# A sparse-attention decoder block on eight cores: new durations in the planner of the attention stage, and gate blocks read out later

## The chip, the cores and the metric

The kernel runs on the 8 cores of one Trainium2 chip. Each core runs the same program on its own rows and does not talk to the others. The metric is the device time in microseconds of the slowest core, as the median of several runs.

Five engines matter here, each with an instruction stream of its own that it works through in order: TensorE (PE, matrix products into PSUM banks), ScalarE (ACT, functions of PSUM or SBUF data), VectorE (DVE, elementwise work and reductions), GpSimd (POOL, used here only to issue the weight loads) and SyncE (SP, used here only to issue the other DMA transfers). They meet at semaphores.

## The reference

One decoder layer for x of shape (4, 2048, 2048):

```python
h = rmsnorm(x);  proj = h @ w_in                      # 10320 columns
q, k, v, q_i, k_i, w_i, u_b, v_b, g_a, g_b = split(proj)
score = sum_h w_i[t,h] * relu(q_i[t,h] . k_i[s])      # 16 indexer heads of 64, causal
sel   = top_k(score, 256)                             # per query
out_a = softmax(q.k_sel * scale + t5_bias) v_sel      # 8 heads of 128
out_b = gelu(u_b) * (W_spatial @ rmsnorm(gelu(v_b)) + b)
merged = sigmoid(g_a) * (out_a @ w_proj_a) + sigmoid(g_b) * (out_b @ w_proj_b)
x = x + merged @ w_out
x = x + (silu(h2 @ w_gate) * (h2 @ w_up)) @ w_down,  h2 = rmsnorm(x)
```

## The kernel before

Two cores share one batch element. Each owns 8 of the 16 blocks of 128 query rows and computes keys and values for all 16. The kernel has three parts: stage 0 (normed x, keys, values, indexer keys, bias tables), attention, and the rest (gMLP branch, projections, merge, FFN), which is nearly all dense matmul.

**Attention, per tile of 128 own queries** (k = 7 down to 0; tile k sees 2k+2 key blocks). PE computes indexer scores (`score`, L1190: 64-row matmuls, two heads at once) into two PSUM banks; ACT, seldom DVE, applies relu and weight (L1321, L1500); PE sums the heads with 32-column matmuls (`sum`, L1202), and the sum is copied out as `acc` (L1327). The 256th largest score is found on DVE by 16 halvings of an interval (`halve`: L1522 compares and counts a whole row, L1524 and L1525 move the midpoint; each needs the one before), then `mask` (L1533) writes a 0/1 row. PE turns it (`turn`, L1212), and DVE multiplies the near bias window MW by it (`near`, L1546). MW, 768 KB, is loaded by SP from a DRAM table before each tile (`mw_load`, L1724), as soon as the tile before has used it up. Then for each head and group of up to four key blocks: `qk` (PE L1221, four narrow matmuls), exp on ACT (L1341), mask and bias multiply on DVE (L1558, L1562), `pv` (PE L1235, four narrow matmuls onto the values). At most three groups are between `qk` and `pv`. After three heads DVE normalises (L1572, L1573), and `otr` (L1244, L1346) turns the tile's result.

**The fill.** PE would wait often in this chain, so dense projections are put between: q of 16 blocks, the indexer queries, and 64 gate units. A unit is 16 matmuls of 128x512 (L1131) into bank 0 or 1 and is placed four matmuls at a time (a fill step). When a gate unit is complete, ACT reads it with a tanh (L1373) into a staging place GST, and SP stores that, 256 KB, to DRAM (`gate_store`, L1728). While the first half of the indexer queries is still in use there is one such place (place 0); after that there are four others, used in turn. The read waits for the store that used the place before. Four gate units use one block of weights; when the fourth is complete, POOL issues two DMAs of 512 KB for a later block (L1673).

**What sets the order.** The order of all these steps is made by a planner, class `Attention`, before the program is built. It keeps one clock per engine. `run` books a cost on an engine; each step has a cost formula in it. `lay_out` goes round: it places bisection steps while DVE's clock is at most 1.5 ahead of PE's, then the first piece of work (sum, turn, pv, otr, score, qk) that its clocks call ready; if none is ready, it places a fill step. All engines then follow this one list, each taking the steps that are its own. `Fill.unit` makes the steps of a unit; `gate_place` and `store` give a gate its place and its store. What is left of the fill after the last tile runs densely, then the rest begins.

## Time and profile before

| | |
|---|---|
| device time, median of 3 runs | 2130.93 us (2128.73 to 2204.06) |
| profiled execution, device time | 2134.15 us |
| its span on the slowest core (core 3) | 2132.6 us |
| spans of the other cores | 2116.5 to 2128.0 us |
| PE busy | 2047.6 us, 96% of the span |
| DVE, ACT busy | 711.3 us, 602.1 us |
| attention stage on core 3 | about 333 to 803 us |

Busy time of PE is the union of its matmuls with their pipeline ends, so a gap in it is a true wait. The granted clock is the share of full speed that TensorE's clock gate let through; 1.00 is 2.4 GHz, and the lower of its two levels is 1.2 GHz. Lines of the form "A <- B" say who waited, and what ended the wait. All rows quoted are of core 3, where not said otherwise.

### The profile page before, as it was taken

How to read it: one execution, taken by the hardware profiler on the slowest of the kernel's cores; microseconds unless marked ns; L12 is line 12 of the kernel's file. 1: busy time of each engine (PE TensorE's matmuls, PEld its weight loads, DVE VectorE, ACT ScalarE, POOL GpSimd, SP SyncE). 2: the span in 40 equal slices, each digit the busy share in tenths (PEclk: the TensorE clock that was granted, in tenths of full speed). 3: DMA queues.
4: the chain of work that ended last, by engine and by line, in shares of the span. 5: the costliest groups of instructions: out<-in, count | busy, mean ns of one | idle time of the engine just before them, and what ended most of it. 6: DMA issues, size and time to landing. Idle time of an engine off the chain costs nothing.

```text
span 2132.6 us, 31777 instructions; the slowest of 8 cores (2116.5 to 2132.6 us)
## 1 busy us (share of the span) xinstructions
PE 2047.6 (96%) x12102; PEld 1067.1 (50%) x12102; DVE 711.3 (33%) x1327; ACT 602.1 (28%) x1058; POOL 129.9 (6%) x249
## 2 busy tenths in 40 slices
PE   4999999998999899999999799999999999999999
PEld 3894443344454444844478544444444444444444
DVE  2523213888878770037632501111021111000112
ACT  3634555887776541320000500000000000000000
POOL 0000000100000000000000000000000000000000
PEclk9999999999999999999999999999999999999999
DMA  8650358663343446835995244444344444444554
GB/s 218 184 90 13 59 105 135 99 90 81 75 104 86 110 118 154 194 60 122 254 235 114 48 79 79 71 72 75 75 78 75 85 72 73 78 79 79 109 114 114
DMA packets 77060, 221.53 MB, mean 104 GB/s; under 512 B 15024, under 2 KB 17712, under 8 KB 72560
## 3 DMA queue, kind: packets, MB, share of 16 engines
q0 software_dynamic: 35280, 137.33, 38.2%
q1 hardware_dynamic: 41632, 82.16, 11.9%
q8 instruction: 101, 1.65, 0.3%
q14 instruction: 47, 0.39, 0.1%
HBM read 328.20 MB, written 29.88 MB: 168 GB/s over the span
## 4 chain that ended last, share of the span: by engine, by line
PE 82%; DVE 8%; DMA 5%; issue 3%; ACT 2%; DVEq 0%; POOL 0%; ACTq 0%; SPq 0%; POOLq 0%
PE ps L1131 62%; PE ps L1142 14%; DVE arena L1522 3%; DMA arena<-w_in 2%; PE ps L1190 1%; DMA gscr<-arena 1%; DVE arena L1558 1%; PE ps L1235 1%; PE ps L1163 1%; PE ps L1202 1%; DMA arena<-escr 1%; DMA arena<-w_out 1%; PE ps L1221 1%; DVE arena L1418 1%; ACT arena L1281 1%
## 5 line engine op out<-in xcount | busy, mean ns | idle before, releaser
L1131 PE MATMUL ps<-arena 128*128 128x512 bf16 (+2 forms) x8256 | 1567.8, 348 | 7.2 <-DMA arena<-w_in 3.1
L1131 PEld LDWEIGHTS ps<-arena 128*128 128x128 bf16 (+1 forms) x8256 | 797.2, 98 | 687.3 <-issue 40.9
L1142 PE MATMUL ps<-arena 128*128 128x512 bf16 x1408 | 304.2, 379 | 2.0 <-DVE arena L1642 2.0
L1395 ACT ACTIVATE arena<-ps 128x512 f32<-128x512 f32 x88 | 52.6, 598 | 688.9 <-PE ps L1131 688.9
L1642 DVE TENSOR_TENSOR arena<-ps,arena 128x512 bf16<-128x512 f32 x88 | 60.8, 691 | 540.2 <-PE ps L1131 540.2
L1142 PEld LDWEIGHTS ps<-arena 128*128 128x128 bf16 x1408 | 137.6, 98 | 168.6 <-issue 3.0
L1522 DVE TENSOR_SCALAR_CACHE_REDUCE arena<-arena 128x2048 bf16<-128x2048 f32 (+6 forms) x112 | 172.7, 1542 | 5.9 <-DVE arena L1525 0.3
L1321 ACT ACTIVATE arena<-ps,arena 128x512 bf16<-128x512 f32 (+1 forms) x271 | 159.2, 658 | 37.0 <-PE ps L1190 35.8
L1649 DVE TENSOR_TENSOR arena<-arena,ps 128x512 f32<-128x512 f32 x64 | 44.0, 687 | 262.1 <-PE ps L1142 262.1
L1281 ACT ACTIVATE arena<-arena 128x2048 bf16<-128x2048 f32 x24 | 45.8, 1906 | 232.3 <-DVE arena L1636 223.1
L1341 ACT ACTIVATE arena<-ps,arena 128x512 bf16<-128x512 f32 (+1 forms) x160 | 95.9, 656 | 42.8 <-PE ps L1221 42.6
L1673 POOL DMA_DIRECT2D arena<-w_in x96 | 51.0, 538 | 846.5 <-PE ps L1131 771.1
L1462 DVE SCALAR_TENSOR_TENSOR arena<-ps,arena 128x512 bf16<-128x512 f32 (+1 forms) x52 | 39.0, 750 | 110.0 <-ACT arena L1302 109.5
L1418 DVE SCALAR_TENSOR_TENSOR arena<-arena 128x2048 bf16<-128x2048 f32 x24 | 56.3, 2347 | 44.5 <-ACT arena L1283 33.3
L1235 PE MATMUL ps<-arena 128*128 128x129 bf16 x576 | 52.0, 220 | 19.6 <-DVE arena L1562 12.2
L1373 ACT ACTIVATE arena<-ps 128x512 f32<-128x512 f32 x64 | 38.8, 606 | 93.5 <-PE ps L1131 83.0
L1163 PE MATMUL ps<-arena 128*128 128x128 bf16 x384 | 27.2, 226 | 39.3 <-DVE arena L1418 37.4
L1190 PE MATMUL ps<-arena 64*128 64x512 bf16 (+1 forms) x304 | 54.8, 370 | 6.0 <-ACT arena L1321 3.5
L1235 PEld LDWEIGHTS ps<-arena 128*128 128x128 bf16 x576 | 36.0, 97 | 47.9 <-issue 41.5
L1221 PE MATMUL ps<-arena 128*128 128x128 bf16 x576 | 50.5, 221 | 4.1 <-ACT arena L1321 3.2
L1636 DVE SCALAR_TENSOR_TENSOR arena<-ps,arena 128x256 f32<-128x256 f32 x64 | 26.5, 423 | 70.9 <-PE ps L1131 70.9
L1558 DVE TENSOR_TENSOR arena<-arena 128x512 bf16<-128x512 bf16 (+2 forms) x128 | 43.3, 358 | 19.1 <-ACT arena L1341 13.1
(105 smaller groups left out, 797.3 us busy)
## 6 DMA issues: line engine op xcount, KB each, us to landing
arena<-w_in POOLq DMA_DIRECT2D x96, 512.0 KB, 8.7
arena<-w_gate POOLq DMA_DIRECT2D x44, 512.0 KB, 7.1
arena<-w_up POOLq DMA_DIRECT2D x44, 512.0 KB, 6.4
arena<-x_perm SPq DMA_DIRECT2D x16, 1024.0 KB, 6.6
gscr<-arena SPq DMA_DIRECT2D x64, 256.0 KB, 3.1
arena<-gscr SPq DMA_DIRECT2D x64, 256.0 KB, 8.8
arena<-w_down POOLq DMA_DIRECT2D x16, 1024.0 KB, 7.5
arena<-x_perm SPq DMA_DIRECT2D x32, 256.0 KB, 15.3
```

Of the source, the lines that this page charges most:

```text
L1131: ins = e.matmul(out, lhs(c), rhs(c), start=(c == 0), stop=(c == u.mms - 1))
L1142: ins = e.matmul(psb[tt], aT[:, f0 + c, tt * 128:(tt + 1) * 128], slot[:, c, :], start=(f0 + c == 0), stop=(f0 + c == 21))
L1190: ins = e.matmul(psb[w.bank[i]][:, 0:wc], qiT[k // 4][64 * a:64 * a + 64, 8 * (k % 4) + g, :], kiT2[64 * a:64 * a + 64, c0:c0 + wc], start ...
L1221: ins = e.matmul(psb[w.bank][:, (j - g0) * 128:(j - g0 + 1) * 128], kT[j // 8][:, h, (j % 8) * 128:(j % 8 + 1) * 128], qT[:, h, k * 128:(k ...
L1235: ins = e.matmul(psb[w.bank][:, hh * 130:hh * 130 + 129], PT[w.n % 3][:, (j - g0) * 128:(j - g0 + 1) * 128], V[:, j, h, 0:129], start=(j = ...
L1281: link(e.activation(out=xn, in_=xb, func=AF.Square, accum_out=sc[:, 0:1]))
L1321: e.activation(out=Rt[slots[i]][:, 0:wc], in_=psb[w.bank[i]][:, 0:wc], func=AF.Relu, scale=absw[:, x:x + 1]).then_inc(SEM['relu_a'])
L1341: e.activation(out=PT[w.n % 3][:, 0:wg], in_=psb[w.bank][:, 0:wg], func=AF.Exp, scale=SCALE, bias=csm[:, 4 + h:5 + h]).then_inc(SEM['ex'])
L1418: e.scalar_tensor_tensor(out=xn, in0=xb, scalar=sc[:, 2:3], in1=GB, op0=ALU.mult, op1=ALU.mult).then_inc(SEM['n_xn'])
L1522: link(e.tensor_scalar(out=m01[:, 0:Sk], in0=acc[k % 2][:, 0:Sk], scalar1=cMid, scalar2=None, op0=ALU.is_ge, op1=ALU.add, accum_out=cCnt))
L1558: ins = e.tensor_tensor(out=pv, in0=pv, in1=mT[:, g0:fa1, :], op=ALU.mult)
L1642: e.tensor_tensor(out=aT[:, 2 * (f2 % 11) + cc, n * 512:(n + 1) * 512], in0=psb[u.bank], in1=sg[cc * 2 + n], op=ALU.mult).then_inc(SEM['u'])
```

## The change

There are two parts.

First, cost formulas in the planner. A score piece costs PE 0.05 + ... instead of 0.08 + ...; its relu on ACT 0.22 + 0.40 instead of 0.26 + 0.43 (for 512 columns); a sum 0.08 + 0.25 instead of 0.25 + 0.25; `qk` and `pv` 0.07 per key block instead of 0.1; exp 0.23 + ... instead of 0.26 + ...; `turn` 0.08 instead of 0.06 per block, `otr` 0.6 instead of 0.5. On DVE a halving costs 0.92 + Sk/960 instead of 0.75 + Sk/960, `bound` 0.2 more. A fill step costs PE 0.08 more when the step before it was not a fill step.

Second, a gate unit that is complete is no longer read out at once. It is held (`hold`). `read_gates`, called once per round of `lay_out`, places the read when the planner's clocks say that the unit is complete and that the staging place's last store has landed (3.8 after its read, by the planner) to within 0.3 of ACT's clock. If the fill wants the unit's bank before that, `bank_wanted` places the read first. The instructions themselves, their number and sizes are the same, and so are the waits on semaphores; their order changes.

```diff
@@ -56,6 +56,7 @@
         self.last_unit = {}
         self.next_block = 0
         self.at = {}
+        self.gates = None
 
     def add(self, kind, *p, **f):
         self.steps.append(Step(kind, p, **f))
@@ -173,8 +174,11 @@
             o.use(blk)
             if i0 == 0:
                 b = o.take()
+                if o.gates:
+                    o.gates.bank_wanted(b)
                 r = o.up('normed_unit') - 1 if kind in NORMED else 0
-                box['u'] = Unit(kind, o.n, b, o.bank_open[b], blk, p, r, o.cnt[kind], mms)
+                held = len(o.gates.held) if kind == 'gate' else 0
+                box['u'] = Unit(kind, o.n, b, o.bank_open[b], blk, p, r, o.cnt[kind] + held, mms)
                 o.n += 1
             u = box['u']
             o.steps.append(Step('mm', p, u, i0, i1))
@@ -183,14 +187,14 @@
                 if kind in NORMED:
                     o.add('square', u=u)
                     self.defer(6, lambda: normed(o, u))
+                elif kind == 'gate':
+                    o.gates.hold(u)
                 else:
-                    if kind == 'gate':
-                        o.gate_place(u)
                     o.add('out', u=u)
                     o.opens(u.bank, out_sem(u))
                     if kind == 'pb':
                         o.up('pb')
-                if after:
+                if after and kind != 'gate':
                     after(u)
         for i0 in range(0, mms, step):
             i1 = min(mms, i0 + step)
@@ -393,12 +397,17 @@
         self.mw_n = 0
         self.mw_k = None
         self.c_done = set()
+        self.dense = False
+        self.held = []
+        self.store_t = [0.0] * 5
 
     LAT = 0.2
 
     def run(self, eng, cost, ready=0.0):
         t = max(self.t[eng], ready + self.LAT) + cost
         self.t[eng] = t
+        if eng == 'PE':
+            self.dense = False
         return t
 
     def choose(self, ready, act, dve, lean=1.0):
@@ -435,10 +444,10 @@
             self.fill_upto('qi0')
         banks = self.open_bank(2)
         tiles = TILES_OF[jb][2 * half:2 * half + 2]
-        ready = self.run('PE', 0.08 + 0.25 * wc / 512, max(self.pool[b] for b in banks))
+        ready = self.run('PE', 0.05 + 0.25 * wc / 512, max(self.pool[b] for b in banks))
         evs, frees = [], [o.bank_open[b] for b in banks]
         for i, b in enumerate(banks):
-            ev, t = self.choose(ready, 0.26 + 0.43 * wc / 512, 0.21 + 0.54 * wc / 512,
+            ev, t = self.choose(ready, 0.22 + 0.40 * wc / 512, 0.21 + 0.54 * wc / 512,
                                 0.0 if self.bis_k not in self.done_x else RELU_LEAN)
             evs.append(ev)
             self.pool[b] = t
@@ -471,7 +480,7 @@
             ready = self.relu_t[nb]
         b = self.sum_bank
         free = o.bank_open[b]
-        t = self.run('PE', 0.25 + 0.25 * wc / 512, ready)
+        t = self.run('PE', 0.08 + 0.25 * wc / 512, ready)
         ev = ''
         if jb == 3:
             ev, t = self.choose(t, 0.6 * wc / 512, 0.69 * wc / 512, 0.5)
@@ -498,7 +507,7 @@
             if k not in self.done_x:
                 return False
             o.add('bound', k, *o.at['acc', k])
-            self.run('DVE', 0.15 + Sk / 960.0 + 0.9, self.acc_t[k])
+            self.run('DVE', 0.35 + Sk / 960.0 + 0.9, self.acc_t[k])
             self.bis = list(range(NIT + 1))
             return True
         if self.bis[0] == 0 and k < 7 and (k + 1) not in self.turned:
@@ -506,7 +515,7 @@
         it = self.bis.pop(0)
         if it < NIT:
             o.add('halve', k, it, o.cnt['mtr'])
-            self.run('DVE', 0.75 + Sk / 960.0, self.turned.get(k + 1, 0.0))
+            self.run('DVE', 0.92 + Sk / 960.0, self.turned.get(k + 1, 0.0))
         else:
             o.add('mask', k)
             self.masked[k] = self.run('DVE', 0.45 + Sk / 1920.0)
@@ -531,7 +540,7 @@
         k, j0, j1 = self.turn_left.pop(0)
         b = self.open_bank()[0]
         free = o.bank_open[b]
-        t = self.run('PE', 0.06 * (j1 - j0), max(self.masked[k], self.pool[b]))
+        t = self.run('PE', 0.08 * (j1 - j0), max(self.masked[k], self.pool[b]))
         ev, t = self.choose(t, 0.2 + 0.1 * (j1 - j0), 0.15 + 0.067 * (j1 - j0), 0.0)
         self.pool[b] = t
         o.opens(b, 'mT_' + ev)
@@ -574,8 +583,8 @@
         n = self.n_pair + self.qk_at
         b = self.open_bank()[0]
         free = o.bank_open[b]
-        t = self.run('PE', 0.1 * (g1 - g0), self.pool[b])
-        t = self.run('ACT', 0.26 + 0.107 * (g1 - g0), max(t, self.pt_t[n % 3]))
+        t = self.run('PE', 0.07 * (g1 - g0), self.pool[b])
+        t = self.run('ACT', 0.23 + 0.107 * (g1 - g0), max(t, self.pt_t[n % 3]))
         self.pool[b] = t
         o.opens(b, 'ex')
         jw0 = max(0, 2 * k - 1)
@@ -606,7 +615,7 @@
             r = max(r, self.pool[self.pv_bank])
             self.pool[self.pv_bank] = 1e9
         b = self.pv_bank
-        t = self.run('PE', 0.1 * (g1 - g0), r)
+        t = self.run('PE', 0.07 * (g1 - g0), r)
         self.pt_t[n % 3] = t
         o.add('pv', k, h, g0, g1, self.c_at, bank=b, free=o.bank_open[b], n=n)
         self.pv_at += 1
@@ -631,7 +640,7 @@
         o, k = self.o, self.otr_left
         b = self.open_bank()[0]
         free = o.bank_open[b]
-        t = self.run('PE', 0.5, max(self.oat_t, self.pool[b]))
+        t = self.run('PE', 0.6, max(self.oat_t, self.pool[b]))
         ev, t = self.choose(t, 1.02, 0.69, 0.0)
         self.pool[b] = t
         o.opens(b, 'oa_' + ev)
@@ -641,11 +650,39 @@
         o.at['oa', 1 if k >= 4 else 0] = (o.cnt['oa_a'], o.cnt['oa_d'])
 
 
+    def hold(self, u):
+        self.held.append((u, self.t['PE'] + 0.9))
+
+    def read_gate(self):
+        o = self.o
+        u, done = self.held.pop(0)
+        i = self.place(u)
+        o.add('out', u=u)
+        o.opens(u.bank, 'gate')
+        t = self.run('ACT', 0.6, max(done, self.store_t[i]))
+        self.store_t[i] = t + 3.8
+        self.store(u)
+
+    def bank_wanted(self, b):
+        while any(u.bank == b for u, _ in self.held):
+            self.read_gate()
+
+    def read_gates(self):
+        late = self.o.at.get('qi1_used')
+        while self.held:
+            u, done = self.held[0]
+            i = 0 if late is None else (1 + u.k % 4)
+            if max(done, self.store_t[i]) > self.t['ACT'] + 0.3:
+                return
+            self.read_gate()
+
+
     def fill_step(self):
         d = self.fill
         n0 = len(self.o.steps)
         cost = d.step()
-        self.t['PE'] += 0.2157 * cost
+        self.t['PE'] += 0.2157 * cost + (0.0 if self.dense else 0.08)
+        self.dense = True
         if 2 not in self.pool and d.pos > d.marks['q0'] and not d.late:
             self.pool[2] = self.t['PE'] + 3.0
         for s in self.o.steps[n0:]:
@@ -653,7 +690,7 @@
                 self.run('ACT', 0.6 if s.kind == 'square' else 1.25, self.t['PE'])
                 if s.kind == 'normed':
                     self.run('DVE', 0.75, self.t['ACT'])
-            elif s.kind == 'out':
+            elif s.kind == 'out' and s.u.kind != 'gate':
                 self.run('ACT', 0.6, self.t['PE'])
 
     def fill_upto(self, name):
@@ -668,6 +705,7 @@
                   ('pv', self.pv_ready, self.pv), ('otr', self.otr_ready, self.otr),
                   ('score', self.score_ready, self.score), ('qk', self.qk_ready, self.qk)]
         while True:
+            self.read_gates()
             while self.t['DVE'] <= self.t['PE'] + BIS_AHEAD and self.bisect_step():
                 pass
             now = self.t['PE']
@@ -689,6 +727,8 @@
                 best[1]()
             elif not self.bisect_step():
                 break
+        while self.held:
+            self.read_gate()
         o.at['clocks'] = dict(self.t)
         o.at['score'] = self.scored
 
@@ -726,14 +766,16 @@
         gst[u.k] = i
         o.at['gst', u.k] = (i, 16 * uses[i])
         return i
-    o.gate_place = place
     for (g, c2, blk) in bl['gate']:
         for cc in range(2):
             for n in range(2):
-                fm(d, 'gate', (g, 2 * c2 + cc, n), blk, after=store)
+                fm(d, 'gate', (g, 2 * c2 + cc, n), blk)
     o.add('cneg')
     att = Attention(o, d)
+    att.place, att.store = place, store
+    o.gates = att
     att.lay_out()
+    o.gates = None
     d.run()
     o.at['gw'] = {i: 16 * uses[i] for i in range(5)}
 
```

What this does to the order. On PE, in the middle of tile 7: L1235 and L1277 are `pv`, L1221 and L1263 `qk`, L1131 and L1173 fill, L1190 score, L1202 sum (before and after; line numbers of the changed kernel are 42 higher). Before, from the row that holds the 21st to the 23rd `pv` of the tile:

```order
L1235 MATMUL ps<-arena 128x129 x12
L1190 MATMUL ps<-arena 128x512 x4
L1131 MATMUL ps<-arena 128x512 x4
L1221 MATMUL ps<-arena 128x128 x4
L1131 MATMUL ps<-arena 128x512 x4
L1202 MATMUL ps<-arena 32x512 x4
L1190 MATMUL ps<-arena 128x512 x2
L1221 MATMUL ps<-arena 128x128 x4
L1131 MATMUL ps<-arena 128x512 x4
L1221 MATMUL ps<-arena 128x128 x4
L1235 MATMUL ps<-arena 128x129 x4
```

In the changed kernel, from the same three:

```order
L1277 MATMUL ps<-arena 128x129 x12
L1263 MATMUL ps<-arena 128x128 x12
L1173 MATMUL ps<-arena 128x512 x12
L1277 MATMUL ps<-arena 128x129 x8
L1263 MATMUL ps<-arena 128x128 x4
L1277 MATMUL ps<-arena 128x129 x4
L1263 MATMUL ps<-arena 128x128 x8
L1173 MATMUL ps<-arena 128x512 x16
```

Fill now stands in runs of 12 and 16 where it stood in fours. Over the whole stage there are 1336 fill matmuls ahead of the last `otr` (1172 before), and 72 instead of 236 behind it; between a `qk` and its `pv` there are 11.7 fill matmuls on average over the 160 pairs (9.8 before).

On ACT, from the read of the fourth gate unit (the last that uses its block of weights) to the read of the fifth, both into place 0; L1373 and L1415 are gate reads, L1321 and L1363 relu, L1341 and L1383 exp, L1327 and L1369 the copy of a sum. Before:

```order
L1373 ACTIVATE arena<-ps 128x512
L1321 ACTIVATE arena<-ps,arena 128x512 x2
L1341 ACTIVATE arena<-ps,arena 128x512
L1327 ACTIVATE arena<-ps 128x512
L1373 ACTIVATE arena<-ps 128x512
```

In the changed kernel:

```order
L1415 ACTIVATE arena<-ps 128x512
L1363 ACTIVATE arena<-ps,arena 128x512 x6
L1383 ACTIVATE arena<-ps,arena 128x512 x3
L1369 ACTIVATE arena<-ps 128x512
L1415 ACTIVATE arena<-ps 128x512
```

Ten instructions stand between the two reads where four stood. Place 0 serves 14 units instead of 11. On ACT of the changed kernel, from the read of the eighth unit, which again is the last of its block, to that of the ninth (L1388 is the copy of `otr`):

```order
L1415 ACTIVATE arena<-ps 128x512
L1363 ACTIVATE arena<-ps,arena 128x512 x2
L1388 ACTIVATE arena<-ps 128x8x128
L1363 ACTIVATE arena<-ps,arena 128x512 x2
L1415 ACTIVATE arena<-ps 128x512
```

Five instructions stand there, where ten stood. Between the twelfth unit's read and the thirteenth's, both in place 0 now, the changed kernel has eight relus and an exp.

## Rows read from the trace of the kernel before

**Rows 1.** The page: its head.
```profile
span 2132.6 us, 31777 instructions; the slowest of 8 cores (2116.5 to 2132.6 us)
```

**Rows 2.** Busy time by stage: length, engines, granted clock, DMA share, GB/s.
```profile
333.00:803.00 470.00, 434.56 (x3083) 201.89 (x3084) 362.45 (x835) 321.40 (x566) 26.56 (x51) 0.98 0.48 99
803.00:855.00 52.00, 52.00 (x248) 24.10 (x247) 0.69 (x1) 8.96 (x15) 3.69 (x8) 1.00 0.59 142
```

**Rows 3.** Waits of PE, 333 to 803 us: total, times, longest.
```profile
PE ps L1235 <- DVE arena L1562: 12.2, 17, 3.8
PE ps L1235 <- DVE arena L1558: 6.1, 14, 1.1
PE ps L1190 <- ACT arena L1321: 3.5, 1, 3.5
PE ps L1221 <- ACT arena L1321: 3.2, 2, 3.0
PE ps L1131 <- DMA arena<-w_in: 3.1, 1, 3.1
```

**Rows 4.** Timeline of PE: start, length, work, the wait ahead of it.
```profile
520.28 0.37 PE L1190 MATMUL ps<-arena 64*128 64x512 bf16 x1 [3.49 <-ACT arena L1321]
...
548.14 0.38 PE L1221 MATMUL ps<-arena 128*128 128x128 bf16 x4 [3.00 <-ACT arena L1321]
...
741.81 0.84 PE L1235 MATMUL ps<-arena 128*128 128x129 bf16 x6 [3.77 <-DVE arena L1562]
...
779.03 9.66 PE L1131 MATMUL ps<-arena 128*128 128x512 bf16 x44
```

**Rows 5.** Timeline of ACT at the fourth, fifth and ninth gate reads.
```profile
507.19 0.64 ACT L1373 ACTIVATE arena<-ps 128x512 f32<-128x512 f32 x1
...
518.96 0.60 ACT L1373 ACTIVATE arena<-ps 128x512 f32<-128x512 f32 x1 [6.65 <-DMA gscr<-arena]
519.46 2.42 ACT L1321 ACTIVATE arena<-ps,arena 128x512 bf16<-128x512 f32 x4
...
546.82 0.60 ACT L1373 ACTIVATE arena<-ps 128x512 f32<-128x512 f32 x1 [3.67 <-DMA gscr<-arena]
```

**Rows 6.** DMA issues around gate stores 1, 4, 8: KB, us to landing.
```profile
gscr<-arena SPq DMA_DIRECT2D x1, 256.0 KB, 2.0
...
gscr<-arena SPq DMA_DIRECT2D x1, 256.0 KB, 11.0
...
gscr<-arena SPq DMA_DIRECT2D x1, 256.0 KB, 9.3
```

**Rows 7.** DMA issues of MW for tiles 5 and 0.
```profile
arena<-escr SPq DMA_DIRECT2D x1, 768.0 KB, 4.7
...
arena<-escr SPq DMA_DIRECT2D x1, 768.0 KB, 11.2
```

**Rows 8.** Busy time by 10 us, the columns as in rows 2.
```profile
520.00:530.00 10.00, 9.72 (x66) 4.80 (x67) 5.45 (x8) 9.06 (x16) 0.00 (x0) 0.83 0.14 54
...
550.00:560.00 10.00, 10.00 (x79) 4.50 (x78) 7.12 (x14) 8.21 (x19) 0.00 (x0) 0.87 0.07 26
...
740.00:750.00 10.00, 8.19 (x43) 4.18 (x44) 7.14 (x25) 2.36 (x6) 0.00 (x0) 0.66 0.26 97
```

**Rows 9.** Timeline of DVE: the long step of two halvings of tile 6.
```profile
487.52 2.08 DVE L1522 TENSOR_SCALAR_CACHE_REDUCE arena<-arena 128x1792 bf16<-128x1792 f32 x1
...
490.31 2.08 DVE L1522 TENSOR_SCALAR_CACHE_REDUCE arena<-arena 128x1792 bf16<-128x1792 f32 x1
```

**Rows 10.** Another core: waits of PE on core 4, 333 to 803 us.
```profile
PE ps L1235 <- DVE arena L1562: 10.1, 16, 2.7
PE ps L1235 <- DVE arena L1558: 8.0, 16, 1.0
...
PE ps L1190 <- ACT arena L1321: 2.0, 1, 2.0
PE ps L1221 <- ACT arena L1321: 1.4, 2, 1.2
```

## The prediction

> **What bounds the kernel now.** The span is 2132.6 us [rows 1] and the device time of the same execution 2134.15, 1.5 more around it. The median of the runs shown, 2130.93, lies 3.2 below; the sum is made against 2134.15 and 3.2 is taken off at the end. I read the busy time by stage first. From 333 to 803 us, where attention runs, PE is busy 434.6 of 470 us; after it come 52 us of pure gate fill without a gap [rows 2]. The amount of PE work does not change, so the kernel can gain only what PE loses by waiting, 35.4 us, and by a lowered clock, in this stage. Even all of that, about 42 us, only comes up to 2% (42.6 us), which is about what a measurement of this kernel can tell from no change.
>
> Next the waits of PE in the stage [rows 3]. Three kinds carry it. `pv` waits for DVE's mask multiply: 12.2 + 6.1 = 18.3 us in 31 waits, of which one is 3.8 and the other 30 are 14.5 us together, about half a microsecond each. Relu late on ACT costs 3.5 and 3.0 us, once each. One wait of 3.1 us for weights lies at the very start and is not touched. The timelines then say what stands behind the large ones. The waits of 3.49 and 3.00 us [rows 4] each follow a gate read on ACT that stood still 6.65 and 3.67 us for a store of place 0 [rows 5]; that store landed after 11.0 and 9.3 us, where the first took 2.0 [rows 6]. The wait of 3.77 us [rows 4] follows the MW load of tile 0, which took 11.2 us where that of tile 5 took 4.7 [rows 7]. After waits of this size the granted clock drops to the lower level for a while: in the 10 us slices behind them it is 0.83, 0.87 and 0.66 on average [rows 8], which is 1.7, 1.3 and 3.4 us of PE's work lost. Behind the small waits it does not.
>
> **The cost formulas.** They move no work off any engine; they change what PE has to do while a mask is on its way. The old formula for a halving of tile 6 gives 0.75 + 1792/960 = 2.62 us, the new one 2.79. The trace has 490.31 - 487.52 = 2.79 from one halving to the next [rows 9]. So the old list let PE arrive too early by 0.17 us per halving, and 112 halvings stand in the list; the other way, `qk`, `pv` and `sum` were booked longer on PE than the new formulas say, which again made the old plan believe PE to be later than it was. Both errors leave too little fill in front of a `pv`, and both go. The order shows the effect: 11.7 fill matmuls between a `qk` and its `pv` instead of 9.8. A fill matmul takes 9.66/44 = 0.22 us [rows 4], so each `pv` has 0.4 us more cover, against 30 waits that average 14.5/30 = 0.48 us. The waits are not all equal, so some 4 to 5 us of the longer ones remain: I take 10 us off. Bounds: 14.5 if all go, and nothing if DVE starts its masks later by as much, because they wait for exps that ACT makes at its own pace. The fill that fills these gaps is the 164 matmuls (36 us) that the new list takes out of the dense stretch behind attention; that stretch shrinks from 52 us to about 16 and nothing in it hid a wait, so taking them costs nothing. 72 matmuls are left at the end, so the fill does not run out before the last tile.
>
> **The held gates.** What decides is when the store of place 0 has landed, and there the plan's 3.8 us meets two kinds of store. Alone it lands after 2.0 us; beside a weight load after 9.3 to 11.0 [rows 6]. The two slow ones are the fourth and the eighth, and that is no accident: the fourth unit uses up its block of weights, so POOL issues 1 MB of loads in the moment in which the read and the store begin. The new list has three such places, since place 0 now serves 14 units: stores 4, 8 and 12. ACT works off such a queue at 2.42/4 = 0.6 us per instruction [rows 5], so I can place the next read. Let t be the start of the read that fills place 0, its store issued at t + 0.7 and landed at t + 10.0. Fifth read: ten instructions behind it, wanted at t + 6.4, ACT stands 3.6 us. Ninth read: the eighth is now placed four ACT instructions after its unit's end, so the load is 2.4 us ahead and the store lands with it near t + 7.6 (t + 9.3 if it takes 11.0); five instructions, one of them about 1 us, so wanted at t + 4.0, and ACT stands 3.6 to 5.3. Thirteenth: nine instructions, wanted at t + 6.0, ACT stands 4.0. Together 11 to 13 us against 6.65 + 3.67 = 10.3 before. PE lost 3.2 us less than ACT at the first and 0.7 less at the second (banks that were already read), so three stalls of about 4 cost PE between 3 and 10 us, against 6.5 now. I put this part at no change, bounds -3.5 and +3.5, the drop of the clock behind it the same as now. What is queued behind a standing read on ACT is the same as now: relus and exps, and behind them PE's sums and `pv`.
>
> A rule of the Trainium skill, DMA: Bandwidth & Descriptors, section on the anatomy of one DMA, gives about 2.0 us plus bytes over 436 GB/s, so an estimate of 2.6 us for a store of 256 KB, and by it all three reads would find the place free. The same page, section on issuing engines not being separate queues, says that transfers from SP and POOL share the same 16 DMA engines and interleave. By that rule a store beside a load ends about when the load does; the trace agrees, with 11.0 and 9.3 us.
>
> **Tile 0 and the rest.** MW of tile 0 again has a weight load close behind it in the list, four fill matmuls on, as before. Between MW's load and the first `pv` stand 40 fill matmuls instead of 36: 0.9 us more cover, less four narrow ones, so the wait of 3.77 becomes about 3.2 and the clock drops as now. Small waits of about a microsecond altogether go with the fill. I take 2 us for both.
>
> **The sum.** 2134.15 - 10 - 0 - 2 = 2122.2; less 3.2 on the scale of the median: **2119 us**. Other cores say the same: core 4 waits 10.1 + 8.0 us for masks and only 2.0 and 1.4 for relus behind the stores [rows 10], so its gain lies in the masks too, and the slowest core stays near the others.
>
> **Rivals.** (a) The stores land in time, so that no read stands on ACT and neither 3.49 nor 3.00 us is waited for, nor the clock lost behind them: 6.5 + 3.0 = 9.5 us more, 2109.5. For it: most stores take 2.0 us. Against it: it needs loads to stop beside stores 4, 8 and 12, and the list puts them there. The formula of the Trainium skill's page on DMA for one transfer would have it so. (b) The order changes, but the mask waits stay, because ACT's exps and not DVE's queue set when a mask starts; then only the 2 us remain: 2129. Against it: ACT is busy 321 of 470 us [rows 2], less than DVE. (c) Slower: the MW load. At tiles 5 and 6 the new list puts a weight load 8 and 12 fill matmuls (1.8 and 2.6 us) behind MW's, where it stood 16 fill matmuls and more behind at tile 5 and just ahead at tile 6. SP issues MW's load only when DVE has masked the last group, so both may start together, as at tile 0, and MW then lands after 11.2 us instead of 4.7 [rows 7]. If PE's cover runs out there as at tile 0, each costs 3.8 of waiting and 3.4 of clock, 14.4 for both, and the kernel ends at 2119 + 14.4 = 2133, slower than before. It decides from the point at which MW lands more than about 8 us after its issue at tile 5, since DVE still has to multiply MW by the mask and make the first masks before the first `pv`, and PE has some 10 us of work there by the order. Before, tile 6 had its load beside MW's and PE lost nothing to MW there, which speaks against the full price.
>
> **How the numbers follow.** The forecast 0.52, (a) 0.15, (b) 0.2, (c) 0.13. Its own range, from 14.5 instead of 10 off and the stores' bounds, is 2111 to 2128. The range for 8 in 10 reaches to (b) and (c) above and to (a) below: 2104 to 2136. Faster by over 2% would need more than all the waiting and clock loss of the stage, 0.03; slower by over 2% would need several stalls that no case here gives, 0.04; within 2%, 0.93.
>
> **What will show it.** In the profile of the changed kernel: PE's waits on the mask lines in the stage at 4 to 6 us besides the one at tile 0, instead of 14.5; attention ending near 825 us with some 16 us of pure fill behind it; three waits of ACT's gate read for a store, the fifth, ninth and thirteenth, together 8 to 13 us; MW of tile 0 still late. I am wrong if the gate reads no longer wait, if MW waits appear at tiles 5 and 6, or if the mask waits keep their sum.

## The result and the profile after

The changed kernel takes 2109.23 us (median of 5 runs, 2105.66 to 2181.39) against 2130.93 for the kernel before in the same series, 21.7 us less by the medians; the ratio is 0.9895, interval 0.9883 to 0.9907, or 1.05% less. Here and in every later series, ratios and intervals leave out the executions of any kernel in which the cores of a die ran at a lower clock and over 1% longer, as in the 2181.39, while medians are over all. The forecast was 2119 us, in the range 2104 to 2136, so 10 us of gain were missing from it. The class, within 2%, is the one that had 0.93.

The profiled execution took 2105.66 us, its slowest core (core 5) 2104.1. Line numbers of the attention are 42 higher than before: the score is L1232, `qk` L1263, `pv` L1277, exp L1383, the mask multiplies L1600 and L1604, the gate read L1415. First the page's head and its row on TensorE:

```profile
span 2104.1 us, 31772 instructions; the slowest of 8 cores (2093.0 to 2104.1 us)
...
PE 2035.3 (97%) x12102; PEld 1066.4 (51%) x12102; DVE 712.2 (34%) x1327; ACT 600.5 (29%) x1058; POOL 130.1 (6%) x249
```

The span fell from 2132.6 to 2104.1, by 28.5 us, and PE's busy time from 2047.6 to 2035.3, by 12.3, with the same 12102 matmuls. So 16.2 us came from idle time and 12.3 from time that counts as busy (as a mean of the eight cores, PE was busy 2041.6 us before and 2031.4 after). (These two executions, on cores 3 and 5, lie 28.5 us apart, the medians 21.7: the one of before was 3.2 above its median, the one of after 3.6 below.) Busy time by stage, with the columns of [rows 2]:

```profile
333.00:830.00 497.00, 475.41 (x3337) 225.63 (x3335) 363.74 (x836) 329.38 (x582) 31.21 (x59) 0.99 0.49 110
830.00:850.00 20.00, 20.00 (x186) 17.92 (x184) 1.71 (x8) 5.88 (x13) 1.13 (x3) 1.00 0.93 220
```

PE idles 21.6 us in 333 to 830, where it idled 35.4 in the attention stage before [rows 2]. The stage now reaches to about 813 us, where the last tile is turned, and some 16 us of pure fill follow, as forecast; the forecast had the end of attention near 825. The waits of PE in the stage (who waits, who ended it: total, times, longest) show which went and which came:

```profile
PE ps L1173 <- ACT arena L1415: 6.0, 4, 1.9
PE ps L1277 <- DVE arena L1600: 4.4, 1, 4.4
PE ps L1173 <- DMA arena<-w_in: 3.4, 1, 3.4
PE ps L1232 <- ACT arena L1383: 3.3, 1, 3.3
PE ps L1232 <- ACT arena L1408: 1.1, 1, 1.1
PE ps L1277 <- DVE arena L1604: 0.8, 2, 0.4
```

The 31 mask waits of 18.3 us [rows 3] are three: two of 0.8 together and one of 4.4. The first row has no counterpart before: fill itself (L1173) waits, four times and 6.0 us in all, for a gate read. The timeline of PE has the places of the large waits:

```profile
533.96 0.37 PE L1232 MATMUL ps<-arena 64*128 64x512 bf16 x1 [3.34 <-ACT arena L1383]
...
609.91 0.49 PE L1277 MATMUL ps<-arena 128*128 128x129 bf16 x4 [4.42 <-DVE arena L1600]
...
653.38 0.81 PE L1173 MATMUL ps<-arena 128*128 128x512 bf16 x3 [1.86 <-ACT arena L1415]
```

The wait at 533.96 is that of a gate read that stood for its store. ACT's waits and its timeline at the fifth, ninth and thirteenth gate reads, the three that the prediction named:

```profile
ACT arena L1415 <- DMA gscr<-arena: 7.1, 2, 5.1
```

```profile
507.92 0.60 ACT L1415 ACTIVATE arena<-ps 128x512 f32<-128x512 f32 x1 [2.01 <-DMA gscr<-arena]
...
532.63 0.60 ACT L1415 ACTIVATE arena<-ps 128x512 f32<-128x512 f32 x1 [5.06 <-DMA gscr<-arena]
...
558.98 0.60 ACT L1415 ACTIVATE arena<-ps 128x512 f32<-128x512 f32 x1
```

The fifth stood 2.01 us at no cost to PE, the ninth 5.06, the thirteenth not at all. The wait at 609.91 is MW of tile 5. SP issued it in the same moment in which POOL issued weights, and DVE stood for it:

```profile
596.56 0.32 SPq L1766 DMA_DIRECT2D arena<-escr  x1
```

```profile
596.33 1.07 POOL L1715 DMA_DIRECT2D arena<-w_in  x2 [20.00 <-PE ps L1173]
```

```profile
605.03 1.76 DVE L1588 TENSOR_TENSOR arena<-arena 128x3072 bf16<-128x3072 bf16 x1 [5.26 <-DMA arena<-escr]
606.92 1.55 DVE L1564 TENSOR_SCALAR_CACHE_REDUCE arena<-arena 128x1280 bf16<-128x1280 f32 x1
...
609.23 0.42 DVE L1600 TENSOR_TENSOR arena<-arena 128x512 bf16<-128x512 bf16 x1 [0.17 <-DVE arena L1567]
```

This load landed after 8.4 us, where tile 5's took 4.7 before [rows 7]. Behind the multiply of MW (L1588) the list has a whole halving (L1564, 606.92 to 609.06) ahead of the first mask (L1600), so PE waited for the load and for the halving. That order is the plan's: it books 3.0 us for the load (`self.mw_t = self.t['DVE'] + 3.0`), so it believed DVE to be free earlier. Tile 0's MW, late before, landed after 6.6 us, and no `pv` waited for it.

What the clock did shows in four 10 us slices, of after, the columns as in [rows 2]:

```profile
530.00:540.00 10.00, 6.25 (x37) 2.98 (x36) 4.27 (x10) 6.38 (x12) 0.00 (x0) 0.83 0.14 48
610.00:620.00 10.00, 10.00 (x80) 5.51 (x80) 7.27 (x17) 6.73 (x12) 0.00 (x0) 0.83 0.06 22
650.00:660.00 10.00, 8.06 (x43) 3.72 (x42) 8.46 (x20) 2.00 (x3) 1.05 (x2) 1.00 0.98 214
...
790.00:800.00 10.00, 8.25 (x42) 3.74 (x40) 6.51 (x23) 2.60 (x4) 1.06 (x2) 1.00 0.41 99
```

The waits of 3.34 and 4.42 us are each followed or surrounded by a slice at 0.83; the slices with waits of 1.86 and 1.75 us for gate reads stay at 1.00. But that is core 5. On cores 1, 2 and 7 of the same execution the same wait of 1.86 us is followed by the lower clock, here on core 1:

```profile
641.38 8.75 PE L1173 MATMUL ps<-arena 128*128 128x512 bf16 x32 [1.86 <-ACT arena L1415]
```

```profile
640.00:650.00 10.00, 8.62 (x32) 3.49 (x32) 7.32 (x18) 1.62 (x3) 0.42 (x1) 0.83 0.80 159
```

And on core 4 the wait for MW, 3.34 us there, leaves it at 1.00. So the length of a wait alone does not tell what it costs in clock. The kernel before has such a case too: on core 2 a wait of 1.68 us for a relu at 518 us lies in a slice at 0.83.

### The profile page after: what moved, and what is told of

It reads as the page before. It is cut to its first block, busy times and chain, and to the rows that moved or that the text cites. A ratio compares the mean times of both kernels' runs of the same rounds, so it can differ in the third digit from the quotient of the medians.

```text
span 2104.1 us, 31772 instructions; the slowest of 8 cores (2093.0 to 2104.1 us)
## 1 busy us (share of the span) xinstructions
PE 2035.3 (97%) x12102; PEld 1066.4 (51%) x12102; DVE 712.2 (34%) x1327; ACT 600.5 (29%) x1058; POOL 130.1 (6%) x249
## 4 chain that ended last, share of the span: by engine, by line
PE 91%; DMA 4%; DVE 2%; ACT 2%; issue 1%; POOL 0%; DVEq 0%; ACTq 0%; POOLq 0%; SPq 0%
PE ps L1173 68%; PE ps L1184 14%; PE ps L1232 2%; DMA arena<-w_in 2%; PE ps L1277 2%; PE ps L1263 1%; PE ps L1244 1%; PE ps L1205 1%; DVE arena L1460 1%; ACT arena L1323 1%; PE ps L1192 1%; DMA arena<-w_out 1%; DMA arena<-x_perm 1%; DVE arena L1564 0%; DMA arena<-escr 0%
## 5 line engine op out<-in xcount | busy, mean ns | idle before, releaser
L1173 PE MATMUL ps<-arena 128*128 128x512 bf16 (+2 forms) x8256 | 1568.8, 347 | 12.0 <-ACT arena L1415 6.0
L1173 PEld LDWEIGHTS ps<-arena 128*128 128x128 bf16 (+1 forms) x8256 | 796.3, 98 | 686.9 <-issue 44.3
L1564 DVE TENSOR_SCALAR_CACHE_REDUCE arena<-arena 128x2048 bf16<-128x2048 f32 (+6 forms) x112 | 172.7, 1542 | 5.5
L1363 ACT ACTIVATE arena<-ps,arena 128x512 bf16<-128x512 f32 (+1 forms) x270 | 158.6, 658 | 34.4 <-PE ps L1232 32.8
L1383 ACT ACTIVATE arena<-ps,arena 128x512 bf16<-128x512 f32 (+1 forms) x160 | 96.4, 652 | 53.7 <-PE ps L1263 52.1
L1232 PE MATMUL ps<-arena 64*128 64x512 bf16 (+1 forms) x304 | 52.9, 371 | 4.6 <-ACT arena L1383 3.3
L1277 PE MATMUL ps<-arena 128*128 128x129 bf16 x576 | 50.5, 221 | 5.5 <-DVE arena L1600 4.4
L1600 DVE TENSOR_TENSOR arena<-arena 128x512 bf16<-128x512 bf16 (+2 forms) x128 | 43.8, 359 | 26.5 <-ACT arena L1383 21.7
L1277 PEld LDWEIGHTS ps<-arena 128*128 128x128 bf16 x576 | 38.3, 98 | 28.3 <-issue 16.4
L1263 PE MATMUL ps<-arena 128*128 128x128 bf16 x576 | 51.1, 221 | 0.2 <-DVE arena L1580 0.2
L1678 DVE SCALAR_TENSOR_TENSOR arena<-ps,arena 128x256 f32<-128x256 f32 x64 | 26.4, 423 | 68.0 <-PE ps L1173 62.7
L1415 ACT ACTIVATE arena<-ps 128x512 f32<-128x512 f32 x64 | 38.0, 601 | 30.1 <-PE ps L1173 22.5
```

Source lines behind the costliest of these rows:

```text
L1173: ins = e.matmul(out, lhs(c), rhs(c), start=(c == 0), stop=(c == u.mms - 1))
L1232: ins = e.matmul(psb[w.bank[i]][:, 0:wc], qiT[k // 4][64 * a:64 * a + 64, 8 * (k % 4) + g, :], kiT2[64 * a:64 * a + 64, c0:c0 + wc], start ...
L1263: ins = e.matmul(psb[w.bank][:, (j - g0) * 128:(j - g0 + 1) * 128], kT[j // 8][:, h, (j % 8) * 128:(j % 8 + 1) * 128], qT[:, h, k * 128:(k ...
L1277: ins = e.matmul(psb[w.bank][:, hh * 130:hh * 130 + 129], PT[w.n % 3][:, (j - g0) * 128:(j - g0 + 1) * 128], V[:, j, h, 0:129], start=(j = ...
L1363: e.activation(out=Rt[slots[i]][:, 0:wc], in_=psb[w.bank[i]][:, 0:wc], func=AF.Relu, scale=absw[:, x:x + 1]).then_inc(SEM['relu_a'])
L1383: e.activation(out=PT[w.n % 3][:, 0:wg], in_=psb[w.bank][:, 0:wg], func=AF.Exp, scale=SCALE, bias=csm[:, 4 + h:5 + h]).then_inc(SEM['ex'])
```

## The experiments

The kernels below are variants of before or of after. Each series has its own runs of the kernel before; the ratios are to these (their medians are 2136.14, 2136.34 and 2139.1 us). Waits are those of PE from 325 to 835 us on the slowest core of each profile. A wait of 3 to 6 us for the first weights stands in all of them.

**The changed kernel again**, in the series of the first experiments.

> The changed kernel again, as the yardstick for the others of this group. Both theories: about 2109 us, ratio to the kernel before 0.988 to 0.991.

2113.28 us, 0.9895 (0.9862 to 0.9927). The waits repeat on another core (7): 6.0 us in 4 for gate reads, 3.6 for MW, 3.6 behind the ninth read, 0.9 for other masks. PE's busy time, as a mean of the eight cores, is 2032.4 us, again some 9 below before. The pattern belongs to the list and not to one execution.

**The formulas alone.** Before, with all new cost formulas; gates are read at once, as before:

```diff
-            self.run('DVE', 0.75 + Sk / 960.0, self.turned.get(k + 1, 0.0))
+            self.run('DVE', 0.92 + Sk / 960.0, self.turned.get(k + 1, 0.0))
...
-        t = self.run('PE', 0.1 * (g1 - g0), r)
+        t = self.run('PE', 0.07 * (g1 - g0), r)
```

> The new cost formulas alone; gate units are read out at once, as before. Theory A (the formulas make the gain, because the list then puts the fill in front of the right value products; holding the gates only costs): mask waits of PE at most 2 us besides one MW wait, the four waits of the fill for a held gate read (6.0 us in the changed kernel) are gone, ACT stands for stores at the fifth, ninth and thirteenth read; 2100 to 2110 us, not slower than the changed kernel. Theory B (the held gates make the gain): mask waits as before and 2120 to 2132 us.

> The formulas alone again, as the yardstick for this group: ratio to the kernel before 0.983 to 0.988, about 2100 to 2106 us.

2102.63 us, 0.9852 (0.9801 to 0.9903), and in the second series 2101.34, 0.9841 (0.9826 to 0.9856): about 33 us less than before, and 11 less than the changed kernel. (In the first series the two intervals overlap; that of the second lies below both of the changed kernel's.) Its waits in the second series, in the same view (lines 4 higher than before; L1325 is the relu, L1377 the gate read, L1577 the normalising of a tile):

```profile
PE ps L1206 <- ACT arena L1325: 3.3, 2, 2.8
PE ps L1194 <- ACT arena L1325: 1.6, 1, 1.6
PE ps L1194 <- ACT arena L1370: 1.1, 1, 1.1
PE ps L1135 <- ACT arena L1377: 1.0, 1, 1.0
PE ps L1248 <- DVE arena L1577: 0.7, 2, 0.4
...
ACT arena L1377 <- DMA gscr<-arena: 16.4, 6, 4.4
```

No mask wait is left that is worth a row, no MW is late, and ACT's gate reads stand 16.4 us for stores (7.2 in the first series), where they stood 10.3 before [rows 5], at a cost to PE of some 5.4 us (2.8 + 1.6 + 1.0). So the formulas carry the whole gain and more, and the list with held gates as they were written gives some 11 us of it back.

**The hold alone.** After, with every formula as before:

```diff
-            self.run('DVE', 0.92 + Sk / 960.0, self.turned.get(k + 1, 0.0))
+            self.run('DVE', 0.75 + Sk / 960.0, self.turned.get(k + 1, 0.0))
...
-        t = self.run('PE', 0.07 * (g1 - g0), r)
+        t = self.run('PE', 0.1 * (g1 - g0), r)
```

> Old cost formulas, gates held by the new rule. Theory A: mask waits of PE 13 to 16 us as before, ACT's stands for stores somewhat shorter, some waits of the fill for held reads; 2127 to 2136 us. Theory B: 2105 to 2115 us.

2137.11 us, 1.0004 (0.9973 to 1.0036): no difference. The mask waits are those of before and fill waits 2.8 us for reads:

```profile
PE ps L1277 <- DVE arena L1600: 10.3, 14, 2.1
PE ps L1277 <- DVE arena L1604: 6.4, 12, 0.9
...
PE ps L1173 <- ACT arena L1415: 2.8, 2, 1.8
```

**Half of the formulas each.** After with DVE's formulas as before (halving and `bound`), and after with PE's and ACT's as before and DVE's new:

```diff
-            self.run('DVE', 0.92 + Sk / 960.0, self.turned.get(k + 1, 0.0))
+            self.run('DVE', 0.75 + Sk / 960.0, self.turned.get(k + 1, 0.0))
```

> The changed kernel with DVE's old cost formulas (halving 0.75 + ..., bound 0.15 + ...); those of PE and ACT are new. If DVE's formulas carry most of the gain: mask waits of PE 6 to 12 us again and 2118 to 2128 us, slower than with the old formulas of PE and ACT (2117.5). If both are needed alike: within 5 us of that one. If PE's formulas carry it: mask waits at most 2 us and 2108 to 2114 us.

```diff
-        ready = self.run('PE', 0.05 + 0.25 * wc / 512, max(self.pool[b] for b in banks))
+        ready = self.run('PE', 0.08 + 0.25 * wc / 512, max(self.pool[b] for b in banks))
...
-        self.t['PE'] += 0.2157 * cost + (0.0 if self.dense else 0.08)
+        self.t['PE'] += 0.2157 * cost
```

> The changed kernel with the old cost formulas of PE and ACT; only those of DVE (halving and bound) are new. If the 0.17 us per halving carries the gain: mask waits at most 4 us and 2106 to 2114 us. If the overbooked qk, pv and sum on PE carry it: mask waits 8 to 14 us and 2118 to 2130 us.

Old DVE: 2117.33 us, 0.9912 (0.9897 to 0.9927). Old PE and ACT: 2117.53, 0.99 (0.986 to 0.9939). The mask rows of the first and of the second:

```profile
PE ps L1277 <- DVE arena L1604: 7.0, 5, 3.7
...
PE ps L1277 <- DVE arena L1600: 0.9, 3, 0.4
```

```profile
PE ps L1277 <- DVE arena L1604: 5.3, 5, 3.8
PE ps L1277 <- DVE arena L1600: 2.5, 6, 0.9
```

Leaving out the longest wait of each, 4.2 and 4.0 us of mask waits remain, of 14.5 before. (The first profile lacks 177 matmul records of its core, which can lengthen its waits; cores 0, 2 and 5 have 2.4 to 2.8.) Either half does most of the work, and the two do not add up. For the second neither forecast came true: 7.8 us of mask waits in all is more than the 4 of the one, and 2117.53 us a little less than the 2118 of the other. The second has 9.7 fill matmuls between a `qk` and its `pv`, by its list, no more than the 9.8 of before. That speaks against the prediction's reason, more fill in front of each `pv`, and led to the next one.

**More fill in front of each `pv`, and nothing else.** Before, with the time at which a mask is thought ready 0.6 later:

```diff
-        self.mask_t[n] = t
+        self.mask_t[n] = t + 0.6
```

> The kernel before with one number changed: the planner takes a mask to be ready 0.6 later than by its formulas, nothing else. If the gain is fill in front of the value products: mask waits of PE at most 5 us instead of 14.5, 2115 to 2122 us, most of the changed kernel's gain without any new duration. Rival (the gain needs the right durations on all engines): mask waits fall less than by half, 2124 us and more.

2141.02 us, 1.0028 (0.9979 to 1.0077): no gain, with 12.8 fill matmuls in front of a `pv`, more than the 11.7 of the changed kernel. Its mask rows (lines as before), the two longest waits, and what went ahead of them on SP and POOL:

```profile
PE ps L1235 <- DVE arena L1558: 14.1, 18, 4.6
PE ps L1235 <- DVE arena L1562: 12.3, 6, 8.7
```

```profile
722.72 0.56 PE L1235 MATMUL ps<-arena 128*128 128x129 bf16 x4 [4.60 <-DVE arena L1558]
...
777.62 0.81 PE L1235 MATMUL ps<-arena 128*128 128x129 bf16 x6 [8.70 <-DVE arena L1562]
```

```profile
709.03 0.32 SPq L1724 DMA_DIRECT2D arena<-escr  x1
...
763.62 0.32 SPq L1724 DMA_DIRECT2D arena<-escr  x1
```

```profile
706.39 1.06 POOL L1673 DMA_DIRECT2D arena<-w_in  x2 [23.64 <-PE ps L1131]
...
762.60 1.06 POOL L1673 DMA_DIRECT2D arena<-w_in  x2 [19.21 <-PE ps L1131]
```

The two long waits are MW loads issued 2.6 and 1.0 us behind weights, which landed after 9.2 and 11.3 us; they cost 13.3 us, where one of 3.77 stood before. The other 22 mask waits still sum to 26.4 - 13.3 = 13.1 us, against 14.5. So fill in front of `pv` does not by itself remove the small waits.

**MW booked at what it takes.** After, with 9.0 us for the load instead of 3.0:

```diff
-        self.mw_t = self.t['DVE'] + 3.0
+        self.mw_t = self.t['DVE'] + 9.0
```

> The changed kernel, but the planner takes 9.0 instead of 3.0 for the load of MW. If the wait of 3.6 to 4.4 us at tile 5 is the late MW of a load that shares the DMA engines with a weight load: that wait goes, and the clock loss behind it, 4 to 8 us in all, 2103 to 2108 us; the waits for held gate reads stay at 6 us. Rival (the wait is DVE's own queue of halvings): it stays, 2109 us and more.

> The changed kernel with MW's load booked at 9.0, again as the yardstick for this group: ratio to the kernel before 0.982 to 0.986, about 2100 us.

2100.52 us, 0.9838 (0.9824 to 0.9853), and again 2103.59, 0.9839 (0.9785 to 0.9892). In the first:

```profile
PE ps L1232 <- ACT arena L1383: 3.1, 1, 3.1
PE ps L1173 <- ACT arena L1415: 2.5, 3, 0.9
```

Tile 5's MW is still issued 0.2 us behind weights (598.61 and 598.39 us) and lands after 7.4, but the first mask now follows its multiply at once (608.05 against 606.12 + 1.76) and PE has fill until then. The wait of 4.4 is gone, and of the 6.0 for gate reads 2.5 are left. Those two, 4.4 + 3.5 = 7.9 us, and the clock behind the first, 1.7, make up 9.6 of the 12 us that were won (0.0057 of 2136). That the waits for gate reads would stay at 6 us was wrong; why the new order has fewer was not tried. With this one number, and the gates still held, the kernel is as fast as with the formulas alone (0.9838 and 0.9841 in the same series). So much of the 11 us is this late MW, which the order with held gates happened to bring about.

**An idle ACT, and a store that takes 9.5 us.** In the plan ACT's clock stands still while it has nothing to do, so the test `max(done, store_t) > t['ACT'] + 0.3` holds a unit long after it is complete, until a new unit wants its bank. This variant of after compares with the later of ACT's and PE's clock, and books 9.5 us for every fourth store:

```diff
-        self.store_t[i] = t + 3.8
+        self.store_t[i] = t + (9.5 if u.k % 4 == 3 else 3.8)
...
-            if max(done, self.store_t[i]) > self.t['ACT'] + 0.3:
+            if max(done, self.store_t[i]) > max(self.t['ACT'], self.t['PE']) + 0.3:
```

> The changed kernel with two repairs of the hold: a gate may be read when PE's clock too is past the moment (an idle ACT's clock stands still), and the store of every fourth unit is booked with 9.5 instead of 3.8. If the hold costs because an idle ACT gets no read, and if stores beside a weight load are what ACT stands for: no wait of the fill for a gate read, ACT's stands for stores at most 2 us, 2097 to 2104 us, as fast as the formulas alone or faster. Rival (holding a gate costs a bank whatever the rule): 2106 to 2112 us.

2105.4 us, 0.9866 (0.9849 to 0.9883). No fill waits for a gate read any more and ACT stands 3.2 us in 2 instead of 7.1, but another MW load is late:

```profile
PE ps L1277 <- DVE arena L1604: 8.8, 2, 8.4
```

```profile
765.35 0.81 PE L1277 MATMUL ps<-arena 128*128 128x129 bf16 x6 [8.43 <-DVE arena L1604]
```

That load was issued at 749.77, 1.6 us behind weights, and landed after 11.3 us. So the forecast of 2097 to 2104 us was missed by a wait that it did not have. A kernel whose plan misbooks this load can meet the collision at another tile with every new order; the list of the formulas alone met none that PE waited for.

**Both.** The last variant with 9.0 for MW as well:

> Both repairs of the hold, and MW's load booked at 9.0 instead of 3.0. If the three waits are separate and each is met by its own number: no MW wait over 1 us, no wait of the fill for a gate read, ACT's stands for stores at most 3 us; 2092 to 2098 us, faster than each repair by itself. Rival (a wait met in one place comes back in another): 2099 to 2106 us.

2096.78 us, 0.9789 (0.9729 to 0.985), the fastest of all: 2.1% under its before, and 7 us under the kernel with the MW edit alone in the same series. Those two intervals overlap, but its four lowest runs, 2092.97 to 2096.78, lie below every run of that kernel (2101.19 and more). Its longest waits but that for the first weights, and ACT's for stores:

```profile
PE ps L1173 <- ACT arena L1415: 1.7, 2, 1.0
PE ps L1232 <- ACT arena L1408: 1.1, 1, 1.1
...
ACT arena L1415 <- DMA gscr<-arena: 3.2, 3, 1.4
```

**Both, without the long store.** The idle test and MW at 9.0, stores at 3.8. By the list this never holds a gate: with the idle test alone it is, step for step, the list of the formulas alone.

> The formulas with gates read at once, and MW's load booked at 9.0 (no hold in effect, stores booked at 3.8). If the stands of ACT for stores cost PE little: 2096 to 2102 us, as the formulas alone or 3 us better, ACT's stands 7 to 16 us. If they cost PE as in the kernel before (a third to a half of the stand, and the clock): 3 to 8 us slower than with the stores booked at 9.5.

2103.66 us, 0.9831 (0.9786 to 0.9875). ACT stands 8.7 us in 4 and PE loses 2.7 and 1.9 for relus; the fill ends ahead of the last tile, so nothing is left to put in front of its steps, and what follows the last gate read takes 1285 us instead of 1277 (means of the eight cores). The intervals of these two overlap as well, but its five lowest runs, 2102.6 to 2104.69, lie above the four lowest of the one before. That fits the second of its two forecasts; how much is the stores' and how much the end of the fill was not taken apart.

## Why the prediction was right, and where not

The direction, the class and the range held; the size came out 10 us short, by two errors of opposite sign that are both larger than that. The formulas were worth about 33 us (two series) where 12 were forecast. The list with held gates cost about 11 where nothing was forecast. That the time came so near is luck in part.

- **What the kernel can gain.** The step "the kernel can gain only what PE loses by waiting, 35.4 us, and by a lowered clock" failed, since it took the idle time of the profile for all that PE loses by waiting. PE's busy time fell by 12.3 us with the same matmuls. By the profiler's clock records the stage lost 8.5 us to the lower clock before and 6.8 after (as a mean of the eight cores 4.3 and 5.3), so about 10 us came out of matmuls that follow each other faster. With the step falls the bound of 2% that the prediction drew from it: the fastest variant came to 2.1%.
- **Waits without a row.** Where those 10 us come from shows in the starts of the matmuls. I take the time from each matmul's start to the next one's, listed waits left out, over the 3318 matmuls from the first score to the last gate fill, as a mean of the six cores whose records are complete. `pv` then takes 36.2 us instead of 40.9, fill 320.2 instead of 323.4, scores 44.7 instead of 46.7, `qk` 34.0 instead of 35.8, together some 12 us. These are waits too, as the traces show when matmuls that wait for a semaphore are set apart; the views give a wait a row from 0.15 us on. From one `pv` matmul to the next the pitch is 0.057 us in both kernels where the second waits for none; where it does, it went from 0.091 to 0.062. A `pv` with a listed wait behind fill starts 0.38 us after the fill matmul on top of that wait, one without a wait 0.22. Over all kinds, outside the lower clock and against the usual pitch of the same pair of kinds, matmuls that wait for no semaphore lose 5.4 us before and 5.7 after. Those whose wait is too short for a row lose 12.4 and 5.7. Those behind a listed wait lose 7.7 and 1.8 beyond what the rows say, as 47 such waits became 12. Fewer changes of the matmuls' form are not the cause: there are 342 before and 346 after. The kernel with later `pv` had some 5 to 8 of these 10 us as well (the more, the more of its lower clock is taken off) and gained nothing, since it waited longer elsewhere.
- **Mask waits.** "I take 10 us off" of 14.5: 13.7 went (0.8 us remain), close to the bound. The reason given, "each `pv` has 0.4 us more cover", falls by two runs: later `pv` with more cover kept 13.1 us of small waits, and the old formulas of PE and ACT with no more cover than before kept only 4.0. What serves is durations that are nearer to the trace on either side: 2.79 us for a halving [rows 9], and for `qk` and `pv` 0.07 us per key block instead of 0.1, where the trace has 0.057. That the plan's clocks otherwise drift apart, so that halvings and masks meet `pv` in another order than planned, fits all this, but how the fill ought to stand was not shown.
- **Held gates.** "The new list has three such places", 11 to 13 us on ACT: two came, 7.1 us. Stores 4, 8 and 12 landed after 8.1, 8.1 and 6.0 us, less than the 9.3 to 11.0 [rows 6] that I had carried over, so the thirteenth read found its place free. PE lost 3.3 us there instead of 6.5. Nothing in the prediction had fill waiting for a read that had been put off (6.0 us): I costed the wait for the store and not what it costs to leave a full bank unread until the next unit wants it. The step that failed is "What is queued behind a standing read on ACT is the same as now", which looked at ACT alone, where the order had also moved the read itself. The 6.0 us, with the late MW of tile 5 and the clock behind it (below, 4.4 and 1.7), come to 12 us, about what this list gave back; the first went with the idle test, the second with MW's booking.
- **MW.** (The tiles run 7, 6, 5, 4, 3, 0, 2, 1, so tile 0 is the sixth.) Tile 0's wait of "about 3.2" did not come, since its load landed after 6.6 us instead of 11.2. At tile 5 rival (c) did come, at half its price: 8.4 us to landing, just past the point of "about 8 us" at which it was to decide, 4.4 us of waiting and a slice at 0.83, 1.7. At tile 6 the load took 5.2 and cost nothing.
- **Rivals.** Of (a), part is true: one of three stores landed in time, and waits behind stores halved. Its "most stores take 2.0 us" is true of place 0 (9 of 11 before took 2.0 to 2.3); over all 64 stores the median is 3.1. (b) is excluded by the mask rows. The time of 2109 that (a) gave is the one measured, but by other terms: it kept the mask term at 10 and knew no wait of fill. The forecast's "own range" of 2111 to 2128 does not follow at its upper end: the one bound it names there, 3.5 us for the stores, gives 2122.5.
- **Signs.** The 16 us of pure fill came. Attention ended near 813 us instead of 825, the mask waits came to 0.8 us instead of 4 to 6, two gate reads stood instead of three, MW of tile 0 was not late, and a wait for MW at tile 5, one of the signs of being wrong, appeared.

Term by term, in the two profiled executions: mask waits -13.7, MW +0.6, relus and exps behind stores -3.2, fill behind gate reads +6.0, smaller waits in the stage about -3.5 (its idle time fell by 13.8), the lower clock -1.7, faster matmuls about -10.6. That is -26.1 of the 28.5; the rest is idle time outside the stage.

## What to carry to other kernels

In an order laid out by a plan, a wrong duration does more harm than the listed waits hold: compare also the pitch of matmuls that wait for a semaphore with that of those that do not. Here right durations on either engine brought most of the mask waits' part. When work is put off until something is free, cost also what it keeps occupied meanwhile (here a bank that fill wants), and look at what the plan's clock of an idle engine says. Book a transfer at what it takes beside the other traffic, here 9 instead of 3 us; cover that hides a late one today is moved by the next change of the order.

## What the runs showed of the hardware

- What a transfer of SP takes beside weights went by how many of POOL's two loads of 512 KB, issued 0.5 us apart, were ahead of it. Over all cores of the 14 profiles, from 470 to 830 us: MW, 768 KB, issued up to 1 us ahead of both took 4.0 to 6.2 us (83 cases). Issued between them it took 5.6 to 9.6 us, median 7.2 (83 cases), and landed 0.8 us (median) before the first load; so issued, 0.2 us behind the first, were the three that took 6.6, 7.4 and 8.4 us. Issued behind both, up to 2 us after the first, it took 9.0 to 12.2 us, median 10.9 (75 cases), and landed 0.2 us (median) after the second load; so did tile 0's 11.2 before [rows 7] and the two of 11.3.
- Stores of 256 KB show the same: a median of 6.2 us issued between the loads (908 cases), landing 0.2 us (median) after the first, and 8.2 us behind both by up to 2 us (623 cases), landing 0.2 us after the second. Store 12 of the changed kernel, 6.0 us, is of the first kind; the fourth and eighth, 8.1 and 8.1 us and before 11.0 and 9.3 [rows 6], were issued behind both loads.
- The clock did not go by the length of a wait alone: a wait of 1.86 us of fill left it at 1.00 over 10 us on core 5 and had it at 0.83 on core 1, and one of 3.3 us for MW was followed by the lower clock on core 0 and not on core 4.
- A listed wait costs PE more than its row: a `pv` behind fill lost 0.16 us beyond it (0.38 against 0.22).
- ACT standing still for stores cost PE a part of the time: 6.5 us of 10.3 before, 3.3 of 7.1 in the changed kernel, 5.4 of 16.4 with the formulas alone.
